# A streaming encoder step: sigmoids computed from tanh, with explicit activation table sets

### Which function is being tuned?

```python
def swiglu(x, w_gate, w_up, w_down):
    return (jax.nn.silu(x @ w_gate) * (x @ w_up)) @ w_down
...
    w_log = -jax.nn.softplus(-(w0 + jnp.tanh(xw @ w1) @ w2).astype(F32)) - 0.5
    decay = jnp.exp(-jnp.exp(w_log))          # exp(-exp(-0.5) * sigmoid(w0 + ...))
    a = jax.nn.sigmoid((a0 + (xa @ a1) @ a2).astype(F32))
    g = jax.nn.sigmoid(xg @ g1) @ g2
```

### What was edited?

Every sigmoid is computed as one half plus one half of tanh(x/2). ScalarE's Exp becomes Tanh; VectorE's addition and reciprocal become one multiply-add, or, in the feed-forward, are folded into the product with the gate (`(tanh + 1) * gate`), the factor one half being applied where `hid_hi` and `hid_lo` are made. The activation table set that holds both the logarithm and the exponential is loaded explicitly at the start of ScalarE's program, behind the two tangents of each feature tile, and behind the last tangents of each feed-forward.

```diff
 # feed-forward, ScalarE (the same for the first pair, which reads gate_t)
-                        act.activation(gate_e[:, q % 2, :], ps[:, bank, 0:HALF], ACT.Exp, scale=-1.0) \
-                           .then_inc(S("gate_exp"), 1)
+                        act.activation(gate_e[:, q % 2, :], ps[:, bank, 0:HALF], ACT.Tanh, scale=0.5) \
+                           .then_inc(S("gate_tanh"), 1)
...
-                        act.activation(hid_hi[:, 2 * pair + p // 2, t0:t0 + HALF], gate_h[:, p % 2, :], ACT.Copy) \
+                        act.activation(hid_hi[:, 2 * pair + p // 2, t0:t0 + HALF], gate_h[:, p % 2, :], ACT.Copy, scale=0.5) \
...
+            if part:
+                act.preload_act_table_set("natural_log_exp_and_others")
 # feed-forward, VectorE (the same for the first pair)
-                        dve.wait_ge(S("gate_exp"), n + 1)
-                        chain(dve.tensor_scalar(e, e, 1.0, None, ADD))
-                        chain(dve.reciprocal(e, e))
-                        read(dve.tensor_tensor(e, ps[:, place[("lin", cg, q)][0], 0:HALF], e, MUL), ("lin", cg, q))
+                        dve.wait_ge(S("gate_tanh"), n + 1)
+                        read(dve.scalar_tensor_tensor(e, e, 1.0, ps[:, place[("lin", cg, q)][0], 0:HALF], ADD, MUL), ("lin", cg, q))
...
-                        dve.tensor_tensor(hid_lo[:, j, t0:t0 + HALF], gate_h[:, p % 2, :],
-                                          hid_hi[:, j, t0:t0 + HALF].bitcast(F32), SUB).then_inc(S("hid_lo_made"), 1)
+                        dve.scalar_tensor_tensor(hid_lo[:, j, t0:t0 + HALF], gate_h[:, p % 2, :], 0.5,
+                                                 hid_hi[:, j, t0:t0 + HALF].bitcast(F32), MUL, SUB).then_inc(S("hid_lo_made"), 1)
 # the gate of the time-mix
-            read(act.activation(halves(low_g[:, :]), pair_of(bank), ACT.Exp, scale=-1.0), key)
+            read(act.activation(halves(low_g[:, :]), pair_of(bank), ACT.Tanh, scale=0.5), key)
...
-        chain(dve.tensor_scalar(low_g[:, :], low_g[:, :], 1.0, None, ADD))
-        dve.reciprocal(low_g[:, :], low_g[:, :]).then_inc(S("low_g_made"), 1)
+        dve.tensor_scalar(low_g[:, :], low_g[:, :], 0.5, 0.5, MUL, ADD).then_inc(S("low_g_made"), 1)
 # act_sigmoids, once for each feature tile
-            read(act.activation(halves(dst_t[:, :]), pair_of(bank), ACT.Exp, scale=-1.0, bias=neg_w0a0[:, n, f:f + 1]), key)
+            read(act.activation(halves(dst_t[:, :]), pair_of(bank), ACT.Tanh, scale=0.5, bias=half_w0a0[:, n, f:f + 1]), key)
+        act.preload_act_table_set("natural_log_exp_and_others")
 # dve_one_plus, now dve_halve
         emptied(dve, ("zw", f))
+        chain.mark(dve.tensor_scalar(sig_w[:, :], sig_w[:, :], 0.5, 0.5, MUL, ADD))
         emptied(dve, ("za", f))
-        dve.tensor_scalar(sig_w[:, :], sig_w[:, :], 1.0, None, ADD)
-        chain(dve.tensor_scalar(gate_a[:, :], gate_a[:, :], 1.0, None, ADD))
+        dve.tensor_scalar(gate_a[:, :], gate_a[:, :], 0.5, 0.5, MUL, ADD).then_inc(S("gate_a_made"), 1)
 # dve_prepare
-        part = T // 4
-        if 6 <= k <= 9:
-            x = sig_w[:, (k - 6) * part:(k - 5) * part]
-            ins = dve.reciprocal(x, x)
-            if k == 9:
-                chain.mark(ins)
...
-        elif 2 <= k <= 5:
-            x = gate_a[:, (k - 2) * part:(k - 1) * part]
-            ins = dve.reciprocal(x, x)
-            if k == 5:
-                ins.then_inc(S("gate_a_made"), 1)
 # the start of ScalarE's program
+            act.preload_act_table_set("natural_log_exp_and_others")
             act_first(act, chain)
```

More of the change, by code:

```diff
@@ L140, in build @@
     vec = fixed("vec", [NV, NF])
-    neg_w0a0 = fixed("neg_w0a0", [2, NF])
+    half_w0a0 = fixed("half_w0a0", [2, NF])
     one_minus_ka = fixed("one_minus_ka", [NF])
@@ L949, in act_ffn @@
                             emptied(act, ("lin", cg + 1, q - 2))
-                        act.activation(gate_e[:, q % 2, :], gate_t[:, q, :], ACT.Exp, scale=-1.0).then_inc(S("gate_exp"), 1)
+                        act.activation(gate_e[:, q % 2, :], gate_t[:, q, :], ACT.Tanh, scale=0.5).then_inc(S("gate_tanh"), 1)
                     elif q < 4:
@@ L1003, in dve_ffn @@
                         t0 = q % 2 * HALF
-                        dve.wait_ge(S("gate_exp"), n + 1)
-                        chain(dve.tensor_scalar(e, e, 1.0, None, ADD))
-                        chain(dve.reciprocal(e, e))
-                        chain(dve.tensor_tensor(e, gate_t[:, q, :], e, MUL))
+                        dve.wait_ge(S("gate_tanh"), n + 1)
+                        chain(dve.scalar_tensor_tensor(e, e, 1.0, gate_t[:, q, :], ADD, MUL))
                         bank = filled(dve, ("lin", cg + 1, q))
@@ L1199, in dve_first @@
         emptied(dve, ("low", 2))
-        chain(dve.tensor_scalar(low_g[:, :], low_g[:, :], 1.0, None, ADD))
-        dve.reciprocal(low_g[:, :], low_g[:, :]).then_inc(S("low_g_made"), 1)
+        dve.tensor_scalar(low_g[:, :], low_g[:, :], 0.5, 0.5, MUL, ADD).then_inc(S("low_g_made"), 1)
         dve.wait_ge(S("tables_in"), 16 * 2)
-        chain(dve.tensor_scalar(neg_w0a0[:, :, :], vec[:, VECTORS.index("w0"):VECTORS.index("w0") + 2, :], -1.0, None, MUL))
+        chain(dve.tensor_scalar(half_w0a0[:, :, :], vec[:, VECTORS.index("w0"):VECTORS.index("w0") + 2, :], 0.5, None, MUL))
         chain(dve.tensor_scalar(one_minus_ka[:, :], vec[:, VECTORS.index("k_a"), :], -1.0, 1.0, MUL, ADD))
@@ L1216, in dve_first @@
         dve_keys(dve, 0)
-        dve_one_plus(dve, 0, chain)
+        dve_halve(dve, 0, chain)
         for k in range(7):
@@ L1829, in dve_rec @@
             if tile_of(i + 1) and k == 1:
-                dve_one_plus(dve, i + 1, chain)
+                dve_halve(dve, i + 1, chain)
             if tile_of(i + 1) and k == 2:
@@ L1921, in dve_norms, with dve_halve @@
         read(dve.tensor_scalar(halves(tmp_q[:, :]), pair_of(bank), 1e-24, None, MAX), ("ss", f))
-    def dve_one_plus(dve, f, chain):
+    def dve_halve(dve, f, chain):
         emptied(dve, ("zw", f))
+        chain.mark(dve.tensor_scalar(sig_w[:, :], sig_w[:, :], 0.5, 0.5, MUL, ADD))
         emptied(dve, ("za", f))
-        dve.tensor_scalar(sig_w[:, :], sig_w[:, :], 1.0, None, ADD)
-        chain(dve.tensor_scalar(gate_a[:, :], gate_a[:, :], 1.0, None, ADD))
+        dve.tensor_scalar(gate_a[:, :], gate_a[:, :], 0.5, 0.5, MUL, ADD).then_inc(S("gate_a_made"), 1)
     def gram_masks(name):
@@ L1945, in dve_prepare @@
     def dve_prepare(dve, f, k, chain):
-        part = T // 4
-        if 6 <= k <= 9:
-            x = sig_w[:, (k - 6) * part:(k - 5) * part]
-            ins = dve.reciprocal(x, x)
-            if k == 9:
-                chain.mark(ins)
-        elif k == 10:
+        if k == 10:
             chain.wait()
```

### Where does the old version spend its time?

How to read it: one execution, slowest core, us unless ns; L and a number is a source line. 1 busy time by engine, 2 the same in 40 slices (tenths; PEclk the granted TensorE clock), 3 DMA queues, 4 the chain that set the end, 5 groups by cost and what they waited for, 6 DMA issues and landing times.

```text
span 2083.9 us, 37525 instructions
## 1 busy us (share of the span) xinstructions
PE 1941.6 (93%) x15616; PEld 1828.3 (88%) x15616; DVE 1290.7 (62%) x2061; ACT 778.8 (37%) x1346; POOL 166.7 (8%) x167
## 2 busy tenths in 40 slices
PE   4999978888888999999999999998999999999996
PEld 3999757777777899999999999995679999999996
DVE  7755567888875469772366454265745977236754
ACT  6744344555544343221122143236844322112222
POOL 0000222222230000000000000003300000000000
PEclk9999999999999999999999999999999999999998
DMA  4121000000002211212221222416521121221111
GB/s 172 42 81 49 11 1 15 15 15 15 14 14 84 82 66 62 81 66 82 96 77 51 77 81 81 162 56 261 198 82 61 61 81 67 77 99 64 66 64 64
DMA packets 30327, 150.72 MB, mean 72 GB/s; under 512 B 4784, under 2 KB 7600, under 8 KB 17872
## 3 DMA queue, kind: packets, MB, share of 16 engines
q1 hardware_dynamic: 30160, 148.32, 20.3%
HBM read 137.84 MB, written 10.47 MB: 71 GB/s over the span
## 4 chain that ended last, share of the span: by engine, by line
PE 79%; DVE 13%; ACT 4%; issue 3%; DMA 0%; DVEq 0%; POOL 0%; ACTq 0%; SPq 0%; POOLq 0%
PE ps L642 18%; PE ps L644 18%; PE ps L643 18%; PE ps L1465 3%; PE ps L733 2%; PE ps L734 2%; PE ps L735 2%; DVE w_lo L637 2%; DVE gram L1941 1%; PE ps L2146 1%; PE ps L1450 1%; DVE mix_f L1229 1%; DVE x_lo L791 1%; PE ps L1496 1%; PE ps L2166 1%
## 5 line engine op out<-in xcount | busy, mean ns | idle before, releaser
L642 PE MATMUL ps<-x_hi,w_hi 128*128 128x320 f32 x2192 | 685.0, 312 | 41.8 <-DVE x_lo L791 21.3
L644 PE MATMUL ps<-x_hi,w_lo 128*128 128x320 f32 x2192 | 681.0, 311 | 0.0
L643 PE MATMUL ps<-x_lo,w_hi 128*128 128x320 f32 x2064 | 641.3, 311 | 0.0
L637 DVE TENSOR_TENSOR w_lo<-raw,w_hi 128x2048 fp32r<-128x2048 f32 (+3 forms) x109 | 227.5, 2087 | 388.8 <-ACT w_hi L631 388.8
L642 PEld LDWEIGHTS ps<-x_hi,w_hi 128*128 128x128 f32 x2192 | 416.1, 190 | 47.7 <-issue 30.0
L644 PEld LDWEIGHTS ps<-x_hi,w_lo 128*128 128x128 f32 x2192 | 415.9, 190 | 0.0
L643 PEld LDWEIGHTS ps<-x_lo,w_hi 128*128 128x128 f32 x2064 | 391.6, 190 | 0.2
L631 ACT ACTIVATE w_hi<-raw 128x2048 fp32r<-128x2048 f32 (+3 forms) x109 | 190.1, 1744 | 409.8 <-PE ps L644 409.8
L642 PE MATMUL ps<-hid_hi,w_hi 128*128 128x320 f32 x704 | 217.4, 309 | 0.0
L643 PE MATMUL ps<-hid_lo,w_hi 128*128 128x320 f32 x704 | 217.4, 309 | 0.0
L644 PE MATMUL ps<-hid_hi,w_lo 128*128 128x320 f32 x704 | 217.4, 309 | 0.0
(11 more groups left out here) (274 smaller groups left out, 2951.0 us busy)
## 6 DMA issues: line engine op xcount, KB each, us to landing
raw<-in_w_gate SPq DMA_DIRECT2D x22, 1024.0 KB, 4.8
raw<-in_w_up SPq DMA_DIRECT2D x22, 1024.0 KB, 4.8
raw<-in_w_down SPq DMA_DIRECT2D x16, 768.0 KB, 4.4
raw<-in_w_down SPq DMA_DIRECT2D x16, 640.0 KB, 3.9
raw<-in_w_kv SPq DMA_DIRECT2D x8, 1024.0 KB, 4.9
past_k<-in_past_k SPq DMA_DIRECT2D x8, 1024.0 KB, 7.0
past_v<-in_past_v SPq DMA_DIRECT2D x8, 1024.0 KB, 4.9
raw<-in_w_r SPq DMA_DIRECT2D x4, 1024.0 KB, 6.8
```

Of the source, the lines that this page charges most:

```text
L637: dve.tensor_tensor(w_lo[:, c % 2, 0:n], raw[:, c % 2, 0:n], w_hi[:, c % 2, 0:n].bitcast(F32), SUB) \
L642: pe.matmul(out, w, x, start=start, stop=False)
L643: pe.matmul(out, w, xl, start=False, stop=False)
L644: return pe.matmul(out, wl, x, start=False, stop=stop)
```

### How long did it take before?

| what | value |
|---|---|
| median of three runs | 2094.43 us |
| the profiled execution: time, span | 2085.73 us, 2083.9 us |
| TensorE busy | 1941.6 us (93%) |
| VectorE, ScalarE busy | 1290.7 us (62%), 778.8 us (37%) |
| 310 to 360 us, a round: TensorE, VectorE, ScalarE busy | 42.8, 37.1, 22.0 us of 50 |
| the same, granted clock of TensorE | 0.92 |
| 460 to 510 us, a later round: TensorE, VectorE, ScalarE busy | 45.5, 42.8, 26.1 us of 50 |
| the same, granted clock of TensorE | 1.00 |
| 700 to 1095 us (mostly feed-forward 0): TensorE busy | 389.8 us of 395 |
| reciprocals of the gates (L1019, 80 of 2153 ns) | 172.3 us |
| reciprocals of sig_w (L1950, 32 of 1140 ns, median) | in quarters of a tile, as those of gate_a |
| TensorE's waits at the entry of feed-forward 0 (690 to 830 us) | for gate_e 2.8 us, for w_lo 1.9 us |
| TensorE's waits at the entry of feed-forward 1 (1600 to 1680 us) | for gate_e 2.8 us, for w_lo 1.4 us |

### What was expected?

It took the recurrence rounds' small-tile handoffs between TensorE, VectorE and ScalarE, and the two feed-forward entries, to bound the kernel. Terms -8.9 - 2.6 - 1 + 7.7 gave about -5 us: 2089.5 us, range 2079 to 2100.

### Faster or slower?

Slower: a run takes 0.68% more time than it did.

The changed kernel is slower: 2103.28 us (median of 7 executions, 2101.12 to 2109.9) against 2090.25 us for the kernel before (7 executions, 2086.17 to 2097.56). The ratio is 1.0068, 95% interval 1.0049 to 1.0087. The profiled execution took 2101.12 us, its span is 2099.3 us, 15.4 us more than before.

What follows compares the result with a forecast made beforehand.

Steps and rivals of the forecast that it cites:

- the load ahead of the tangent fits in the idle time: Recurrence rounds: the load before tanh fits in the 1.5 us ScalarE idles there, so it adds nothing.
- the load behind the second tangent: Recurrence rounds: standing before bk_tok on ScalarE's chain, it delays the chain 1.28 us in six rounds, +7.7 us.
- the wait for bk_tok: Recurrence rounds: already seen seven times, cited where the load behind the second tangent would delay the chain, 1.28 us a round.
- the strongest way to a slower kernel: Later recurrence rounds: ScalarE delay drops TensorE's clock 1.00 to 0.92, 3.6 us in four rounds, about 2104 us; slower: 0.17.
- the waits for the gates and the weights at the two entries: Feed-forward entries: VectorE is late; hidden-gate waits of 5.6 us and w_lo waits of 1.9 and 1.4 us go, -8.9 us.
- The loads saved in the roots: Exp loads behind first and last root go, -2.6 us; first recurrence round loses one between roots, gains one, about -1 us.
- The reciprocals of the recurrence: Recurrence rounds: 8 of 1.14 us a tile count as nothing, since the chain runs through TensorE and ScalarE.
- That TensorE is busy throughout the feed-forward: Feed-forward beyond its entries: TensorE busy 395 of 400 us, so most of 172 us of gate reciprocals goes without moving the end.

Runs made afterwards that it cites:

- the changed kernel with fillers: Changed kernel, both loads in place, plus six matmuls on a constant tile per round, two ahead of each of three waits for ScalarE: 2084.19 us, ratio 0.9979.
- both moved, with fillers: Changed kernel with tanh load ahead of the sigmoids' waits, logarithm-and-exponential load ahead of the roots, plus the same constant-tile matmuls: 2083.78 us, ratio 0.9971.

### Why was the prediction wrong?

**The main cause.** Each feature tile but the first brings two table loads onto ScalarE's chain between the logits and the first state matmul: one ahead of tanh, one behind it, 1.28 us each, seven times, 18 us. TensorE, which waits meanwhile, runs the recurrence at a lower granted clock on top of it. With the same loads at two other places in ScalarE's order, and nothing else changed, the kernel took 2063.5 to 2082.4 us in ten executions instead of 2101.1 to 2109.9 us in seven, and the part of a round from the logits to the first state matmul went from 8.83 us back to 6.35 us (6.34 to 6.60 us before the change, at the higher clock). With two such loads put into the kernel before, arithmetic untouched, it took 2129.0 us instead of 2088.3 us. Of the 13 us between the medians about 3 are what is left at equal clock, of the loads (+18 us) and the gains (-15 us), and about 10 are clock; this is worked out below.

**The step that failed: "the load ahead of the tangent fits in the idle time".** The prediction saw 1.5 us a round in which ScalarE idles before sig_w, and put the 1.28 us load into it at no cost. The load did not go there. In the changed kernel the load has 11.4 us of idle time before it, ended by the logits' matmul, and sig_w has 0.1 us. The kernel sets three waits ahead of the first sigmoid, the last of them for the logits' bank, and in the chain ScalarE's wait for the bank ends at 415.11 us and the load starts at 415.14 us: the load stands behind that wait. The roots of the norm show the other case. They wait for one thing, and in the kernel before their load ran ahead of the wait, with the idle time behind it:

```profile
L828 ACT ACT_TABLE_LOAD x5 | 6.4, 1283 | 0.1
L828 ACT ACTIVATE rms_inv<-rms_tmp 128x640 f32<-128x640 f32 x5 | 3.7, 738 | 19.3 <-DVE rms_tmp L864 19.3
```

By what rule the load is placed among the waits no run shows. An explicit load at the head of the sigmoids, ahead of their waits, took 13 us off (2089.85 us). This term was 0 in the sum and is 9 us of loads.

**The step that was right, but small: the load behind the second tangent.** It was counted as 1.28 us in six rounds, 7.7 us. It stands in seven, 9 us. Moved to the roots, it took 10 us off (2093.41 us). The delay was right, the place where TensorE would show it was not: the wait for bk_tok, which the prediction named, kept its 9.0 us, and the wait for inv_f, which stands ahead of it, grew from 4.0 to 8.7 us.

**The clock, which the prediction named as the strongest way to a slower kernel and left out of its sum.** It put this way at 2104 us, for a clock of 0.92 in four later rounds; the clock was 0.90 in the two stretches from 410 to 510 us, where the kernel before had 1.00, and the time 2103.28 us. The mechanism was the right one, but that the number agrees so well is luck: it counts one load a round on the chain instead of two, and it starts from the 2094.43 us of three executions, where seven gave 2090.25 us. How much of the outcome is clock can be read from executions of one and the same kernel: the kernel before took 2078.7 us in an execution with a granted clock of 0.983, 2088.3 us with 0.979 and 2103.1 us with 0.969. A straight line through its 55 executions on record beside the experiments falls by about 16.5 us for each 0.01 of clock. These are the mean distances of the versions' executions from that line, which estimate what each is worth at equal clock:

| version | executions | clock | distance from the line, us |
|---|---|---|---|
| the changed kernel | 7 | 0.969 to 0.973 | +3.3 |
| the load for tanh moved | 10 | 0.972 to 0.978 | -5.5 |
| the load behind tanh moved | 10 | 0.969 to 0.979 | -3.4 |
| both moved | 10 | 0.975 to 0.985 | -15.0 |
| Exp and reciprocals in the recurrence, one table set | 10 | 0.978 to 0.985 | -13.0 |
| the kernel before, tanh in the feed-forwards alone | 10 | 0.975 to 0.983 | -9.3 |
| the kernel before with fourteen loads more | 4 | 0.963 to 0.967 | +18.3 |
| the changed kernel with fillers | 10 | 0.978 to 0.984 | 0.0 |
| both moved, with fillers | 10 | 0.970 to 0.984 | -3.2 |

So the fourteen loads are worth 18 us in both directions (from +3.3 to -15.0 us when they are moved, +18.3 us when they are put into the kernel before), which is their own length. The changed kernel is 3.3 us slower at equal clock; the other 10 us of the 13 between the medians are clock (0.972 by the median instead of 0.978), which it loses in every execution and the kernel before only in some. That it loses it by idling in those gaps is shown by useless matmuls put into them: with both loads in place the clock rose to 0.978 to 0.984 and the time fell to 2084.2 us. The Trainium skill, "TensorE: Matmul & The Clock Gate", section "HAM oscillation — how this bites in real kernels", describes the like for a kernel whose matmuls wait for data between blocks: the clock goes to half, and the next block starts slowly. The traces agree in kind: behind the two loads of the round at 413 us the clock was 0.51 for 10 us. The gaps here are of another origin: three waits for ScalarE in a round, of up to 1.4 us each. Why one execution of a kernel loses more clock than the next was not settled; the version with both loads moved ranged from 0.975 to 0.985.

**The gains, which were right in size.** Tanh in the feed-forwards alone took the kernel before from 2088.3 to 2078.99 us, 9.3 us, where 8.9 us were predicted from the waits for the gates and the weights at the two entries. The agreement is closer than the reasons for it: 5.6 us of waits for the gates and 1.4 us for w_lo went away, the 1.9 us for w_lo at the first entry stayed, and where the other 2 us come from was not looked into. The loads saved in the roots, put at 3.6 us, are 3.7 us by the table above (from -9.3 to -13.0 us, between two versions that differ by these loads and by the one gate of the time-mix). The reciprocals of the recurrence were rightly counted as nothing, or nearly: with Exp and reciprocals there, under one table set, the last logits of the recurrence start at 556.8 us, with tanh and both loads moved at 557.7 us; over the whole kernel at equal clock the two are 2 us apart. That TensorE is busy throughout the feed-forward was read rightly, though the figure is 389.8 us of 395 and not 395 of 400.

**The sum, mended.** At equal clock: -9 (feed-forward) -4 (roots) -2 (tanh in the recurrence, its loads apart) +18 (loads) is +3 us. The clock, 0.978 to 0.972, adds about 10 us. That is +13 us, where the medians moved by 13.0 us.

**How dear a load is.** The Trainium skill, "ScalarE: Activation LUTs", section "What ACT_TABLE_LOAD costs", gives 1283 ns for the load and about 1380 ns for a drain, 2.66 us for each switch of the set; by that the two loads of seven rounds would be an estimated 37 us. The trace agrees with the 1283 ns; the drain is not seen in it: between the second sigmoid and the load behind it are 0.02 us, and the part of the round grew by some 2.5 us for two loads.

### What carries over to other kernels?

A table load costs by its place, not by its number: of two versions with the same loads, the one with the loads at places where TensorE does not wait for ScalarE was 1% faster than the kernel before, and the other 0.7% slower. Where a load is placed automatically, read in the trace whether the idle time stands before the load or before the activation: before the load means that the load runs after the wait, and is on the chain if another engine waits for the activation. And when a chain of many short rounds grows by 2 us a round, look at TensorE's granted clock before pricing it: with fourteen loads more it doubled the loss, 18 us to 41 us.

### What did the runs show of the hardware that was not expected?

- One kernel's executions differ by their granted clock more than many changes bring: the kernel before, in 55 executions beside these experiments, took 2078.7 us at a clock of 0.983 to 2103.2 us at 0.969. Comparing executions of two kernels at the same clock separated gains of 4 us that medians of few executions would hide.
- Fourteen loads of 1.28 us on ScalarE cost 41 us at the end, 18 us by themselves and the rest with a clock that went from about 0.978 to 0.965.
- Useless matmuls made a kernel faster (2103.3 to 2084.2 us) where TensorE had short gaps in every round, and slower (about 2072 us, the median of ten executions, to 2083.8 us) where they were on a round's chain and lengthened it from 6.35 to 8.06 us (8.83 and 8.78 us in the first case).
